# A ring of landed weight chunks, from eight slots to six

## The chip, the cores and the metric

The kernel runs on one core of one Trainium2 chip. The metric is the device time of one execution in microseconds (us). TensorE (PE in the profile) multiplies, VectorE (DVE), ScalarE (ACT) and GpSimd (POOL) do the elementwise work, and SyncE (SP) issues nearly all transfers from HBM. Each engine runs its own list of instructions; semaphores tie them together.

## The reference

One step of a diffusion backbone for 512 latent and 128 context tokens of width 1024, all in float32. A mixer (a gated recurrence and a retention group) comes first, then a mixture of 16 experts. It is this second part that the change touches:

```python
probs = jax.nn.softmax((h @ router_w).astype(jnp.float32), axis=-1)
gate, idx = lax.top_k(jnp.swapaxes(probs, 1, 2), cap)
xs = h[b_idx, idx]
hid = jax.nn.silu(jnp.einsum('becd,edf->becf', xs, wg)) * jnp.einsum('becd,edf->becf', xs, wu)
ye = jnp.einsum('becf,efd->becd', hid, wd) * gate[..., None].astype(h.dtype)
return jnp.zeros_like(h).at[b_idx, idx].add(ye)
```

Every expert takes its 64 best latent tokens and its 16 best context tokens, so 80 rows, and has three weight matrices (gate and up 1024 x 2048, down 2048 x 1024) of 8 MiB each. All 16 experts together are 384 MiB of weights, and each weight is used for 80 rows only.

## The kernel before

**Stages.** The prologue (modulation vectors, input projection, mixer, output projection, router) takes the first 490 us of the span. The experts follow, one after the other, and then a short tail that normalizes the sum of the expert outputs and writes the result.

**Chunks.** The weights of an expert come in 24 chunks of 1 MiB (128 partitions x 2048 float32 values), each with one transfer that SP issues (L300). A pass of the loop body uses them in this order, counted here as positions 0 to 23: positions 0 to 7 are four pairs of a gate and an up chunk for the second half of the hidden width; 8 to 11 are down chunks; 12 to 19 are four pairs of the next expert's first half; 20 to 23 are down chunks. TensorE uses a pair at once (`gate_up`: it waits for both chunks, runs 24 matmuls at L1047, L1049 and L1052, and then raises the semaphore `x_used` by 2) and a down chunk alone (`down`: 12 matmuls at L1064 and L1069, then `x_used` by 1). Between the pairs stand small transposes of the hidden rows (L1078) and of the next expert's gathered rows (L1033).

**The ring.** A landed chunk lies in a slot of `ring`. Slots 0 to 3 are the buffer `raw`, the others are regions of the buffer `arena` from column 8192 on, 2048 columns each. SP may issue the load of chunk n once the chunk that lay in its slot is used up, which `load` (L293) states as a wait on `x_used` for chunk n - RING. SP's list is in order, so a load that waits holds back all later ones.

**Indirect transfers.** At the end of each expert GpSimd issues a scatter that adds the 80 output rows to `f_rows` in HBM (L1572), and right after it a gather of the 80 rows of an expert to come (L1561). They go through a queue of their own on the same 16 DMA engines.

**Loops.** On SP the loop has one pass for each expert. On TensorE the first two passes and the last two are written out, and a loop of six turns with two passes each stands between them.

**The gain of the last norm.** `ffn_post` (512 KB) is loaded near the end of SP's list, into a slot that is free by then, and used by VectorE in `gate_row` (L1361) while the last down chunks are multiplied.

Of the kernel before, what the change touches and what calls it, by code (L numbers as in the profile page):

```python
# [25 lines left out]
D = 1024  # L26
# [11 lines left out]
NB = FF // 512  # L38
EPS = 1e-6

RAW, RING, WS = 4, 8, 3
CH = 2048


# [17 lines left out]
N_BODY = N_EXP + 8  # L62
N_RING = N_EXP + RAW
N_LAND = N_EXP + N_ADA
RING_SLOT = (0, 1, 2, 4, 5, 6, 7, 3)
DVE_COLS = 1536


# [11 lines left out]
def build(nc, x_ctx, x_lat, vectors, state_ret, ada_w, ada_b, norm_mix_post, norm_ffn_post, w_in, lru_wa, lru_wi,  # L80
# [27 lines left out]
    def region(at, *shape):  # L108
        n = 1
        for s in shape:  # L110
            n *= s
        v = arena[:, at:at + n]
        if len(shape) == 1:
            return v
        names = " ".join("abcd"[:len(shape)])
        return v.rearrange(f"p ({names}) -> p {names}", **{"abcd"[i]: shape[i] for i in range(len(shape))})
# [28 lines left out]
    ring = [raw[:, i, :] for i in range(RAW)] + [region(8192 + 2048 * i, CH) for i in range(RING - RAW)]  # L145
# [19 lines left out]
    xs = [xs_t[:, i, :].rearrange("p (k s) -> p k s", k=KT) for i in range(2)]  # L165

    g2_row = [region(5120, D), region(17408, D)]
    ffn_post = ring[RING_SLOT[(8 + N_BODY - N_RING) % RING]][:, 0:D]

    ident = const[:, C_ID:C_ID + P]  # L170
    zeta = const[:, C_ZETA:C_ZETA + 8].rearrange("p (h d) -> p h d", h=HEADS)
# [61 lines left out]
    def expert_source(e, kind, b, part):  # L233

        if kind == "d":
            w = exp_down[bass.ds(e, 1), b * 512:(b + 1) * 512, :].rearrange("o (p j) n -> p (o j) n", p=P)
            return w[:, 2 * part:2 * part + 2, :]
        w = {"g": exp_gate, "u": exp_up}[kind]
        w = w[bass.ds(e, 1), :, b * D:(b + 1) * D].rearrange("o (k p) n -> p (o k) n", p=P)
        return w[:, 2 * part:2 * part + 2, :]  # L240

    def body_chunks(last):

        def pair(b, nxt):

            return [(kind, b, part, nxt) for part in range(4) for kind in "gu"]

        def rows(b):

            return [("d", b, half, 0) for half in range(2)]  # L250

        if last:
            return pair(1, 0) + rows(0) + rows(1) + rows(2) + rows(3)
        return pair(1, 0) + rows(0) + rows(1) + pair(0, 1) + rows(2) + rows(3)
# [13 lines left out]
    def place(n):  # L268

        return PLACE["w", n] if n < N_EXP else N_LAND + n - N_EXP  # L270

    def landed(n):

        return ring[place(n) % RAW] if n < N_RING else ring[RING_SLOT[(n - N_RING) % RING]]

# [11 lines left out]
    def prologue_load(sp_e, p):  # L287
        if p >= RAW:
            slot_free(sp_e, *LANDING[p - RAW])
        sp_e.dma_start(ring[p % RAW].rearrange("p (k n) -> p k n", n=512), prologue_source(*LANDING[p])).then_inc(raw_in[p % RAW], 16)  # L290


    def load(sp_e, n, e, src, cols):  # L293
        before = n - RAW if n < N_RING + RAW - 1 else n - RING
        slot = place(n) % RAW if n < N_RING else RING_SLOT[(n - N_RING) % RING]
        if n < N_RING:
            slot_free(sp_e, *LANDING[place(n) - RAW])
        else:
            slot_free(sp_e, "w", before, e)
        sp_e.dma_start(landed(n).rearrange("p (k n) -> p k n", n=cols), src).then_inc(raw_in[slot], 16)  # L300
# [21 lines left out]
    def expert_landed(pe, n, e):  # L322
# [3 lines left out]
        else:  # L326
            slot, turn = RING_SLOT[(n - N_RING) % RING], (n - N_RING) // RING + 1
            pe.wait_ge(raw_in[slot], e * (16 * PER_E // RING) + 16 * (turn + (place(N_RING) // RAW if slot < RAW else 0)))
        return landed(n).rearrange("p (k n) -> p k n", n=D)

    def expert_used(eng, n, e):

        eng.wait_ge(x_used, e * PER_E + (n - N_EXP + 1))
# [28 lines left out]
    LAST = NEXP - 1  # L362
# [3 lines left out]
    @block.sync  # L366
    def _(sync):
        for p, who in enumerate(LANDING):
            prologue_load(sync, p)
            if who == ("w", 15):  # L370
                sync.wait_ge(ada_row, 10)
                sync.dma_start(mg1[2:3, :], ada_b[16:24, :].rearrange("(o a) b -> o (a b)", o=1)).then_inc(gbias1, 16)
            if who == ("w", 6):

                sync.wait_ge(gw_0, 2)
                for kind, w in ((0, lru_wa), (1, lru_wi)):
                    for par_h in range(2):
                        at = slice(64 * par_h, 64 * par_h + 64)
                        for d in range(2):
                            heads = w[d, par_h::2].rearrange("h i j -> i h j")  # L380
                            for i in range(2):
                                sync.dma_start(gw[i][at, :, kind, d, at], heads[:, 2 * i:2 * i + 2, :]).then_inc(gw_in, 16)
        def first_loads(some):
            for i in some:
                kind, b, part = FIRST_CHUNKS[i]
                load(sync, N_EXP + i, 0, expert_source(0, kind, b, part), D)

        first_loads((0,))
        sync.wait_ge(fz, 1)
        for t in range(TILES):  # L390
            sync.dma_start(f_rows[t * P:(t + 1) * P, :], zeros).then_inc(f_zero, 16)
        for t in range(TILES):
            sync.wait_ge(xn2_rd, t + 1)
            sync.dma_start(xn2_rows[t * P:(t + 1) * P, :], xn2[:, t, :]).then_inc(xn2_out, 16)

        first_loads(range(1, 7))
        sync.wait_ge(xn2_out, 16 * TILES)
        first_loads((7,))

        def body(e, last):  # L400
            for i, (kind, b, part, nxt) in enumerate(body_chunks(last)):
                load(sync, N_BODY + i, e, expert_source(e + nxt, kind, b, part), D)


        sync.wait_ge(xg_in, 16)
        sync.wait_ge(ada_row, 12)
        sync.dma_start(rows[2:3, :], ada_b[40:48, :].rearrange("(o a) b -> o (a b)", o=1)).then_inc(gbias2, 16)
        sync.wait_ge(f_zero, 16 * TILES)
        sync.wait_ge(x1_sq, TILES)
        sync.wait_ge(x1_rd, TILES)  # L410
        with sync.Fori(0, LAST) as e:
            sync.compute_val(e * (FF * D) * 4)
            body(e, False)
        body(LAST, True)

        expert_used(sync, N_BODY + 8, LAST)
        sync.dma_start(ffn_post, norm_ffn_post.partition_broadcast(P)).then_inc(post_in, 16)
        sync.wait_ge(gr_ev, 8)
        sync.wait_ge(f_add, 16 * NEXP)
        for t in range(TILES):  # L420
            sync.dma_start(facc[:, t, :], f_rows[t * P:(t + 1) * P, :]).then_inc(f_in[t], 16)

        sync.wait_ge(out_lru, 16)
        sync.wait_ge(out_ret, 16 * 2 * HEADS)
        sync.wait_ge(out_y, 16 * TILES)
# [1228 lines left out]
```

## Time and profile before

| | |
|---|---|
| median of 3 runs | 1634.28 us (1629.17 to 1634.35) |
| the profiled execution | 1634.74 us, of which the span from first to last instruction is 1632.9 us |
| TensorE busy | 1465.1 us, 90% of the span |
| VectorE, ScalarE, GpSimd busy | 24%, 18%, 8% |
| chain of work that ended last | PE 82%, DVE 7%, DMA 4%, ACT 3% |
| moved by DMA | 480.05 MB, 294 GB/s over the span; about 390 GB/s in the expert stage |
| issue to landing of a 1 MiB expert chunk | 8.1 to 10.9 us, medians of the groups |

The chain is the list of steps that set the end, followed back from the last instruction. A wait that is not on it costs nothing. The mean busy share hides that the stages have different limits, so the expert stage is read by itself below.

### The profile page before, as it was taken

To read this page: it belongs to the slowest core of one execution; us is meant where nothing else is said; L and a number is where in the kernel's file an instruction comes from. 1 tells how busy PE (TensorE), PEld (TensorE's weight loads), DVE (VectorE), ACT (ScalarE), POOL (GpSimd) and SP (SyncE) were. 2 spreads that over 40 slices of the span, in tenths; PEclk is the share of its full clock that TensorE was granted. 3 is DMA by queue.
4 is the path that set the end of the run, shared out by engine and by line. 5 is a ranking of instruction groups with operands and counts; after the bars stand their busy time and mean duration, and the time that the engine had idled before them with its cause. 6 is when DMAs were issued, how large, how long until landed. Compare 5 with 4: busy or idle time off the path is not lost.

```text
span 1632.9 us, 26566 instructions
## 1 busy us (share of the span) xinstructions
PE 1465.1 (90%) x11393; PEld 612.4 (38%) x11393; DVE 385.1 (24%) x706; ACT 297.1 (18%) x512; POOL 125.6 (8%) x80
## 2 busy tenths in 40 slices
PE   5799888768947999999999999999999999999990
PEld 2587666536822333333233233323323323333330
DVE  1536544332551111111111111111111211112113
ACT  2323444221410011110111101111010110101102
POOL 0412321110000000000000000000000000000000
PEclk9999899878958999999999999999999999999995
DMA  9321110464067999999999999999999999999963
GB/s 361 123 78 52 52 65 30 167 227 152 24 240 293 364 368 396 391 395 398 356 368 388 397 360 372 395 343 376 394 368 368 387 394 343 368 405 386 398 278 137
DMA packets 124287, 480.05 MB, mean 294 GB/s; under 512 B 11534, under 2 KB 13834, under 8 KB 107788
## 3 DMA queue, kind: packets, MB, share of 16 engines
q1 hardware_dynamic: 113796, 453.55, 72.4%
q0 software_dynamic: 3072, 10.49, 2.6%
q10 hardware_dynamic: 7304, 14.23, 2.5%
q8 instruction: 103, 1.69, 0.4%
q14 instruction: 12, 0.10, 0.0%
HBM read 464.59 MB, written 13.64 MB: 293 GB/s over the span
## 4 chain that ended last, share of the span: by engine, by line
PE 82%; DVE 7%; DMA 4%; ACT 3%; issue 2%; ACTq 0%; POOL 0%; SPq 0%; POOLq 0%; DVEq 0%
PE bank L1047 27%; PE bank L1052 14%; PE bank L1064 14%; PE bank L1069 7%; PE bank L358 3%; PE bank L359 3%; PE bank L360 3%; PE bank L1078 3%; DMA raw<-in_ada_w 2%; PE bank L749 1%; PE bank L799 1%; DVE arena L1274 1%; PE bank L881 1%; PE bank L1033 1%; PE bank L1049 1%
## 5 line engine op out<-in xcount | busy, mean ns | idle before, releaser
L1047 PE MATMUL bank<-arena,xs_t 128*32 128x512 f32 x992 | 245.0, 615 | 22.4 <-issue 18.5
L1047 PE MATMUL bank<-raw,xs_t 128*32 128x512 f32 x1056 | 252.8, 600 | 5.3 <-DMA raw<-in_exp_up 4.1
L1049 PE MATMUL bank<-arena,xs_t 128*32 128x512 f32 x1008 | 248.9, 616 | 0.0
L1049 PE MATMUL bank<-raw,xs_t 128*32 128x512 f32 x1040 | 248.6, 599 | 0.0
L1052 PE MATMUL bank<-raw,xs_t 128*16 128x512 f32 x1048 | 201.5, 596 | 0.0
L1052 PE MATMUL bank<-arena,xs_t 128*16 128x512 f32 x1000 | 198.0, 607 | 0.0
L1477 DVE SCALAR_TENSOR_TENSOR arena<-bank,gate,arena 64x512 f32<-64x512 f32 x64 | 48.3, 755 | 526.7 <-ACT arena L683 525.6
L1064 PE MATMUL bank<-arena 128*32 128x512 f32 x1024 | 122.0, 594 | 0.0
L1064 PE MATMUL bank<-raw,arena 128*32 128x512 f32 x1024 | 121.6, 592 | 0.0
L1047 PEld LDWEIGHTS bank<-arena,xs_t 128*32 128x32 f32 x992 | 57.0, 113 | 163.8 <-issue 156.6
L689 ACT COPY arena<-bank 128x320 f32<-128x320 f32 x64 | 27.4, 428 | 481.2 <-PE bank L1078 481.2
L1047 PEld LDWEIGHTS bank<-raw,xs_t 128*32 128x32 f32 x1056 | 58.0, 110 | 141.9 <-issue 136.6
L683 ACT ACTIVATE arena<-bank 64x512 f32<-64x512 f32 x64 | 37.7, 589 | 379.9 <-PE bank L1052 379.1
L1572 POOL DMA_INDIRECT f_rows<-arena,slot_tok x16 | 22.8, 1427 | 1069.0 <-ACT arena L710 1005.1
L1461 DVE TENSOR_TENSOR xs_t<-bank,aff 128x256 f32<-128x256 f32 x64 | 17.8, 320 | 296.1 <-PE bank L1033 296.1
L358 PE MATMUL bank<-w_lo,act_hi 128*128 128x512 f32 x192 | 77.6, 404 | 0.0
L359 PE MATMUL bank<-w_hi,act_lo 128*128 128x512 f32 x192 | 75.0, 391 | 0.0
L360 PE MATMUL bank<-w_hi,act_hi 128*128 128x512 f32 x192 | 74.9, 390 | 0.0
L1052 PEld LDWEIGHTS bank<-raw,xs_t 128*16 128x16 f32 x1048 | 42.4, 98 | 80.7 <-issue 80.7
L1052 PEld LDWEIGHTS bank<-arena,xs_t 128*16 128x16 f32 x1000 | 41.9, 99 | 80.6 <-issue 80.6
L1069 PE MATMUL bank<-raw,arena 128*16 128x512 f32 x512 | 66.6, 592 | 0.0
L1069 PE MATMUL bank<-arena 128*16 128x512 f32 x512 | 66.6, 592 | 0.0
(212 smaller groups left out, 1618.2 us busy)
## 6 DMA issues: line engine op xcount, KB each, us to landing
raw<-in_exp_gate SPq DMA_DIRECT2D x66, 1024.0 KB, 10.2
raw<-in_exp_up SPq DMA_DIRECT2D x65, 1024.0 KB, 10.6
arena<-in_exp_down SPq DMA_DIRECT2D x64, 1024.0 KB, 9.1
raw<-in_exp_down SPq DMA_DIRECT2D x64, 1024.0 KB, 8.1
arena<-in_exp_up SPq DMA_DIRECT2D x63, 1024.0 KB, 10.9
arena<-in_exp_gate SPq DMA_DIRECT2D x62, 1024.0 KB, 9.3
raw<-in_ada_w SPq DMA_DIRECT2D x24, 1024.0 KB, 9.3
raw<-in_w_in SPq DMA_DIRECT2D x12, 1024.0 KB, 5.5
```

Source lines behind the costliest of these rows:

```text
L358: nc.tensor.matmul(out, lh, rl, start=start, stop=False, **kw)
L359: nc.tensor.matmul(out, ll, rh, start=False, stop=False, **kw)
L360: return nc.tensor.matmul(out, lh, rh, start=False, stop=stop, **kw)
L683: nc.scalar.activation(sgl[64:128, b, :], psum[b][0:64, :], ACT.Silu).then_inc(sl_ev, 1)
L689: nc.scalar.copy(hidT[:, b % 2, :], psum[(6, 3)[b % 2]][:, 0:4 * SLOTS]).then_inc(ht_ev, 1)
L1047: mm(psum[b][32 * i:32 * i + 32, :], lat[i], g[:, j, c], start=first, stop=final)
L1049: mm(psum[b][64 + 32 * i:96 + 32 * i, :], lat[i], u[:, j, c], start=first, stop=final)
L1052: last = mm(psum[2][at + 32 * b:at + 32 * b + CAP_C, :], own, w[:, j, b * 512:(b + 1) * 512], start=first, stop=final)
L1064: mm(psum[4][64 * hf + 32 * i:64 * hf + 32 * i + 32, :], x[j][:, 32 * i:32 * i + 32], w[:, j, hf * 512:(hf + 1) * 512], start=first and j ...
L1069: last = mm(psum[5][at:at + CAP_C, :], x[j][:, CAP_L:SLOTS], w[:, j, hf * 512:(hf + 1) * 512], start=first, stop=final)
L1078: last = tr(psum[(6, 3)[b % 2]][:, j * SLOTS:(j + 1) * SLOTS], hb[:, j, :], ident[0:SLOTS, 0:SLOTS])
L1477: stt(hid[0:CAP_L, b, :], psum[b][64:128, :], gate[64:128, p:p + 1], sgl[64:128, b, :], ALU.mult, ALU.mult)
```

## The change

The ring gets six slots instead of eight, so two regions of `arena` (columns 12288 to 16383) are no longer used for chunks. The order of slots is shortened so that a pass of 24 chunks still goes round a whole number of times (four times six instead of three times eight). The gain of the last norm is put into one of the free regions and needs no wait on a chunk any more.

```diff
-RAW, RING, WS = 4, 8, 3
+RAW, RING, WS = 4, 6, 3
...
-RING_SLOT = (0, 1, 2, 4, 5, 6, 7, 3)
+RING_SLOT = (0, 1, 2, 4, 5, 3)
...
-    ffn_post = ring[RING_SLOT[(8 + N_BODY - N_RING) % RING]][:, 0:D]
+    ffn_post = region(12288, D)
...
-        expert_used(sync, N_BODY + 8, LAST)
         sync.dma_start(ffn_post, norm_ffn_post.partition_broadcast(P)).then_inc(post_in, 16)
```

The rule that changes with it, in `load`, stands unchanged in the code and takes RING from above:

```python
before = n - RAW if n < N_RING + RAW - 1 else n - RING
```

On SP, the last expert's loads and the load of the gain stand at the end of the list (`raw` is slots 0 to 3, `arena` the others; `in_exp_gate`, `in_exp_up` and `in_exp_down` are the weights). Before:

```order
L300 DMA arena<-in_exp_gate 128x2x1024 [waits expert_chunk_used]
L300 DMA arena<-in_exp_up 128x2x1024 [waits expert_chunk_used]
L300 DMA arena<-in_exp_gate 128x2x1024 [waits expert_chunk_used]
L300 DMA raw<-in_exp_up 128x2x1024 [waits expert_chunk_used]
...
L300 DMA arena<-in_exp_down 128x2048 [waits expert_chunk_used] x3
L300 DMA raw<-in_exp_down 128x2048 [waits expert_chunk_used] x4
L300 DMA arena<-in_exp_down 128x2048 [waits expert_chunk_used]
L417 DMA arena<-in_norm_ffn_post 128x1024 [waits expert_chunk_used]
```

And in the changed kernel:

```order
L300 DMA arena<-in_exp_gate 128x2x1024 [waits expert_chunk_used]
L300 DMA raw<-in_exp_up 128x2x1024 [waits expert_chunk_used]
L300 DMA raw<-in_exp_gate 128x2x1024 [waits expert_chunk_used]
L300 DMA raw<-in_exp_up 128x2x1024 [waits expert_chunk_used]
...
L300 DMA raw<-in_exp_down 128x2048 [waits expert_chunk_used] x3
L300 DMA arena<-in_exp_down 128x2048 [waits expert_chunk_used] x2
L300 DMA raw<-in_exp_down 128x2048 [waits expert_chunk_used] x3
L416 DMA arena<-in_norm_ffn_post 128x1024
```

The transfers are the same, in the same order, each with a wait on the same semaphore (`x_used`, printed as expert_chunk_used). Their targets are other slots, the value that each waits for is that of the chunk six back instead of eight, and the gain's load has lost its wait. No engine's instructions change places.

## Rows read from the trace of the kernel before

**Rows 1.** Busy time by stretch, two passes: us, engines' busy (count), PE clock, DMA share, GB/s

```profile
725.47:791.50 66.03, 66.03 (x600) 20.13 (x592) 9.72 (x20) 8.75 (x16) 2.33 (x2) 1.00 1.02 392
791.50:863.20 71.70, 67.94 (x605) 21.25 (x608) 9.72 (x20) 8.75 (x16) 2.33 (x2) 0.98 0.96 360
```

**Rows 2.** SP's waits, all: who waited for whom, total us, times, longest

```profile
SPq L300 <- PE bank L1052: 634.7, 128, 14.0
```

**Rows 3.** Line L300, its loads: us from issue to landing

```profile
DMA to landing us min/median/max: 4.9/10.0/17.5
```

**Rows 4.** SP in order of time, positions 1, 2, 3, 5, 6 and 7

```profile
578.72 0.38 SPq L300 DMA_DIRECT2D arena<-in_exp_up  x1
583.30 0.37 SPq L300 DMA_DIRECT2D arena<-in_exp_gate  x1
583.85 0.37 SPq L300 DMA_DIRECT2D raw<-in_exp_up  x1
...
588.32 0.37 SPq L300 DMA_DIRECT2D raw<-in_exp_up  x1
591.03 0.37 SPq L300 DMA_DIRECT2D raw<-in_exp_gate  x1
593.47 0.37 SPq L300 DMA_DIRECT2D arena<-in_exp_up  x1
```

**Rows 5.** SP later in the same pass: positions 9 and 15

```profile
599.22 5.79 SPq L300 DMA_DIRECT2D arena<-in_exp_down  x2
...
616.87 0.37 SPq L300 DMA_DIRECT2D arena<-in_exp_up  x1
```

**Rows 6.** L300's landing times: pairs issued from 578.1, 583.3, 544.6 and 550.3

```profile
DMA to landing us min/median/max: 5.8/7.2/8.7
...
DMA to landing us min/median/max: 6.7/8.4/10.1
...
DMA to landing us min/median/max: 5.3/6.8/8.2
...
DMA to landing us min/median/max: 6.4/8.1/9.8
```

**Rows 7.** The same for single chunks: issued at 588.32, 591.03 and 593.47

```profile
DMA to landing us min/median/max: 10.7/10.7/10.7
...
DMA to landing us min/median/max: 10.5/10.5/10.5
...
DMA to landing us min/median/max: 13.8/13.8/13.8
```

**Rows 8.** PE in order of time: first matmul on positions 0, 6 and 12

```profile
593.22 0.60 PE L1047 MATMUL bank<-arena,xs_t 128*32 128x512 f32 x2
...
610.76 0.62 PE L1047 MATMUL bank<-raw,xs_t 128*32 128x512 f32 x2
...
626.80 0.60 PE L1047 MATMUL bank<-raw,xs_t 128*32 128x512 f32 x2
```

**Rows 9.** POOL in order of time, in the same pass

```profile
596.67 1.47 POOL L1572 DMA_INDIRECT f_rows<-arena,slot_tok  x1 [104.76 <-ACT arena L710]
```

**Rows 10.** PE's waits, all: the loop line

```profile
PE bank L1047 <- issue: 18.5, 5, 3.8
```

**Rows 11.** PE at a loop turn, in order of time

```profile
795.26 0.62 PE L1047 MATMUL bank<-arena,xs_t 128*32 128x512 f32 x2 [3.76 <-issue]
```

**Rows 12.** Busy time by stretch in the prologue: an idle PE and what follows

```profile
131.24:134.00 2.76, 0.51 (x5) 0.54 (x5) 2.07 (x8) 0.00 (x0) 0.00 (x0) 1.00 0.00 0
134.00:137.41 3.41, 3.41 (x10) 2.67 (x9) 0.00 (x0) 0.63 (x2) 0.00 (x0) 0.50 0.00 0
```

**Rows 13.** The gain's load: its issue, and DVE's first use of it

```profile
1572.76 0.33 SPq L417 DMA_DIRECT2D arena<-in_norm_ffn_post  x1
...
1588.29 1.48 DVE L1361 TENSOR_TENSOR arena<-bank,arena 128x512 f32<-128x512 f32 x2 [14.32 <-PE bank L924]
```

**Rows 14.** DMA issues by line, median us to landing: the gain

```profile
arena<-in_norm_ffn_post SPq DMA_DIRECT2D x1, 512.0 KB, 8.1
```

## The prediction, made before the changed kernel ran

> **What bounds the kernel now.** I read the expert stage first, by stretches of one pass, because it is two thirds of the span. A pass of 66.03 us has TensorE busy for all 66.03 of them, at full clock; the DMA engines are busy throughout too, at 392 GB/s [rows 1]. Two resources that are both "full" can't both be the bound, so the second view is SP's waits: the loads spend 634.7 us waiting for the last matmul on a pair (L1052) alone [rows 2]. SP waits for TensorE, TensorE does not wait for chunks, so TensorE is the bound and the transfers are held back by the ring. The third view is how far ahead they are. A chunk takes 10.0 us from issue to landing in the median [rows 3], but that is mostly queueing: chunks issued at 588.32 and 591.03 landed 10.7 and 10.5 us later, so at 599.0 and 601.5 [rows 4, 7], 2.5 us apart. A full queue thus delivers a chunk in 2.5 us, while TensorE uses one in 66.03 / 24 = 2.75 us. DMA is the faster of the two by less than a tenth, which is why a small loss of its working time matters.
>
> One exception: at each of five loop turns TensorE idles 3.6 to 3.8 us with no wait that the profile shows [rows 10, 11], and the pass after it takes 71.70 us [rows 1].
>
> **The change, part by part.** *Fewer slots.* The load of position p waited for the use of p - 8 and now waits for p - 6. As long as TensorE keeps its times, a load is therefore issued exactly when the load two positions later is issued in the profile of before. That gives new issue times as rows: position 1 moves from 578.72 to 583.85, position 7 from 593.47 to 599.22, and position 13 to 616.87 [rows 4, 5]. TensorE wants these pairs at 593.22, 610.76 and 626.80 [rows 8]. So the second chunk of a pair has, from issue to use, 9.4 us at positions 0 and 1, 11.5 us at 6 and 7, and 9.9 us at 12 and 13. I count the other positions, whose pair or down chunk has a longer way to its use, at nothing; if one is late, it is by the tail of the same spread.
>
> What does the second chunk of a pair need when little is queued ahead of it? The trace of before has no kernel with six slots, but it has pairs issued into a short queue. Four of them took 8.7, 10.1, 8.2 and 9.8 us for their second chunk (the maximum of each row) [rows 6], 9.2 us in the mean. I take this mean, as the new queue holds about two chunks when a pair joins it, which is how those four stood; the ends are 8.2 and 10.1.
>
> Positions 6 and 7 have one thing more. The scatter goes out at 596.67 [rows 9], the gather behind it, and they share the engines. The chunk issued at 593.47 landed 13.8 us later, at 607.3, which is 5.8 us after the one before it instead of 2.5 [rows 4, 7]; so the indirect transfers take about 3.2 us of DMA time in each pass. TensorE does not feel it now, since 607.3 is still 3.5 us before 610.76. With six slots, 9.2 + 3.2 = 12.4 us stand against 11.5: the pair is 0.9 us late. There are 15 such passes. Five follow a loop turn, where TensorE's pause also puts the load of positions 6 and 7 later while the scatter starts by the pass before; there the two meet less, and I count nothing. Ten times 0.9 is 9 us.
>
> Positions 0 and 1: 9.2 against 9.4, on time in the mean, but with a spread of a microsecond either way; 0.2 us in each of 15 passes, 3 us. Positions 12 and 13: 9.2 against 9.9, one of the four rows (10.1) is over it, by 0.2; 1 us in all. **Sum: 13 us.** With the least latency, 8.2 (11.4 with the indirect transfers), nothing is late anywhere: 0 us. With the greatest, 10.1 (13.3), the places lose 1.8, 0.7 and 0.2 us in each of 15 passes: 41 us.
>
> A rule of the Trainium skill speaks against any loss. "DMA: Bandwidth & Descriptors", section "Anatomy of one DMA", fits a transfer (of its software path) with about 2.0 us plus its bytes at 436 GB/s. For 1 MiB that is an estimate of 4.4 us, 6.8 us for the second of two, and 10.0 us with the indirect transfers, below all three allowances, so the sum would be 0. This trace does not agree: the shortest landing is 4.9 us [rows 3] and the second chunks take 8.2 to 10.1 [rows 6].
>
> What waits behind a late pair: TensorE's list is in order, so hid transposes, the next pair and its release of slots all shift. The next loads shift by the same amount, which keeps the distances above; a stall is paid once and not again. ScalarE, VectorE and GpSimd wait for TensorE in this stage and have room (9.72, 8.75 and 2.33 us busy in a pass [rows 1]).
>
> *The other slot order and the free regions* move no instruction and cost nothing: transfers of the same size to other columns of the same buffers.
>
> *The gain's load* loses its wait but stands behind all chunk loads on SP. The last chunk load now waits for the chunk six back, two uses later, so the gain goes out about 3 us after 1572.76, near 1576. It took 8.1 us [rows 13, 14], so it is there by about 1584; VectorE wants it at 1588.29, and waits for a matmul there. Cost nothing. Were that cover gone, VectorE's four products would slide toward the scatter of the last expert, and each microsecond would count.
>
> *The prologue and the first eight chunks* keep their four-deep start, since those loads wait by RAW and not by RING, except one whose new wait is met before its turn comes.
>
> **The rivals.** *No change*: the second chunks come in 8.2 to 8.7 us and the indirect transfers overlap with time in which DMA would otherwise idle. For it: two of four rows. Against it: two others and the 3.2 us. Time 1634.
>
> *The clock falls with the stalls.* In the prologue a stretch of 2.76 us in which TensorE worked 0.51 us was followed by 3.41 us at half the clock [rows 12]. A loop turn costs 71.70 - 66.03 = 5.67 us, 3.76 of it idle, so the half clock behind it costs 1.9 us [rows 1, 11]. If stalls of a pair reach about 2 us, each may cost 1.9 us more. With half of 15 passes, 13 + 8 x 1.9 = 28 us, so 1662; with the greatest latencies and every pass, 41 + 28 = 69 us, so 1703. Against it: the stalls worked out above are mostly under 1.8 us.
>
> *DMA becomes the bound.* In the pair issued at 583.30 and 583.85 the second chunk landed 4.0 us after the first, not 2.5 [rows 4, 6]. If every pair ran like that (say 3.7), a pass would need 8 x (3.7 + 2.5) + 8 x 2.5 + 3.2 = 72.8 us of DMA. Ten passes would lose 6.8 us and the five after loop turns 1.1: 74 us, 1708. It decides once the mean of a pair is over about 5.4 us. Against it: when TensorE has to wait, four chunks can be in the queue, and then they land 2.5 us apart. The same page of the Trainium skill, section "Bandwidth", gives about 358 GB/s from HBM to a core; by it 25.2 MB would take 70.3 us in a pass. The 392 GB/s and 66.03 us of before do not agree with it.
>
> *Faster.* The loop turns cost 5 x 5.67 us. If TensorE's instructions come there through the DMA engines and so behind queued chunks, fewer queued chunks shorten the idle; where it falls below the 2 us or so at which the clock held, it returns about 1.7 + 1.9 us a turn, 18 us in all, 1616 without stalls. Against it: nothing shows that the queue is what the idle waits for, and the four other slots are still being filled then.
>
> **How the numbers follow.** The sum of 13 us goes onto the profiled execution, 1634.74, so 1647.7; that execution is 0.46 above the median, so 1647 us. Chances: stalls of 5 to 27 us 0.52; no change 0.19; the clock with the stalls 0.14; DMA as the bound 0.10; faster 0.05. The range is 1633 (no loss) to 1680 (the 41 us bound and some of the clock); it leaves out faster, most of DMA as the bound and the end of the clock's case. The likeliest case alone has 1639 to 1661. A difference under 0.3%, 5 us, can't be told from none: faster 0.05, same 0.19, slower 0.76.
>
> **What would show it.** Right: a row in which TensorE waits at L1047 for a DMA of a gate or up chunk, some 10 to 30 times, 0.2 to 2 us each, most at positions 6 and 7; median landing down to 8 or 9 us; passes of 66 to 68 us. Wrong: passes of 66.03 us as before (then the latencies in a short queue were taken too long), or a clock below 1.00 in passes that hold no loop turn, or DMA busy all the time with passes of 70 us and more. VectorE's wait at L1361 naming a DMA would show the gain's load mis-sized.

## The result, and the profile after

The changed kernel is slower: median 1651.97 us of 4 runs (1649.05 to 1664.14) against 1633.45 us of 4 runs of the kernel before (1629.17 to 1634.35). The ratio is 1.0134, 95% interval 1.0088 to 1.018. The forecast was 1647 us, so its sum of 13 us stands against 18.5 us. The profiled execution took 1664.14 us, 12 us above the median of its own kernel; its rows show where the time goes, and their sizes belong to this execution. Line numbers from the gain's load on are one lower than before (L1047 is now L1046, L1052 is L1051).

The page: the span, and the chain of work that ended last. DMA had 4% of the chain before and has 16% now.

```profile
span 1662.3 us, 26590 instructions
...
PE 70%; DMA 16%; DVE 7%; ACT 3%; issue 3%; SPq 0%; POOL 0%; ACTq 0%; POOLq 0%; DVEq 0%
```

Waits in the changed kernel: SP's for the last matmul of a pair, and TensorE's at the first matmul of a pair (who waited for whom, total us, times, longest).

```profile
SPq L300 <- PE bank L1051: 663.7, 128, 14.6
...
PE bank L1046 <- issue: 19.4, 5, 4.0
PE bank L1046 <- DMA arena<-in_exp_up: 11.7, 8, 1.6
PE bank L1046 <- DMA raw<-in_exp_up: 10.5, 12, 3.7
```

The first row answers to [rows 2]: SP still waits for TensorE. New is that TensorE also waits for up chunks, 20 times, 22.2 us together. One of these, 3.7 us, is the third pair of the first loads, ahead of all passes, where the kernel before waits as well (4.1 us); 19 waits with 18.5 us stand in the passes. Sorted by position, from TensorE's rows in order of time: position 4 has eight waits (11.7 us), position 0 seven (4.7 us), position 12 three (1.7 us), position 6 one (0.4 us). All lie in ten passes; the five passes that begin with a loop turn have none.

Two passes of the changed kernel, by stretches as in [rows 1]:

```profile
731.11:799.50 68.39, 66.59 (x600) 21.10 (x600) 9.72 (x20) 8.75 (x16) 2.33 (x2) 1.00 1.00 376
799.50:872.40 72.90, 68.87 (x601) 20.73 (x600) 9.72 (x20) 8.75 (x16) 2.34 (x2) 0.95 0.95 355
```

An ordinary pass grew from 66.03 to 68.39 us, and TensorE is no longer busy for all of it; a pass with a loop turn from 71.70 to 72.90. The first of them read in detail: SP's issues of positions 0, 1, 4, 5 and 6 in order of time.

```profile
721.00 0.38 SPq L300 DMA_DIRECT2D arena<-in_exp_gate  x1
721.57 0.38 SPq L300 DMA_DIRECT2D raw<-in_exp_up  x1
...
728.73 0.37 SPq L300 DMA_DIRECT2D raw<-in_exp_gate  x1
731.17 0.37 SPq L300 DMA_DIRECT2D arena<-in_exp_up  x1
736.75 0.37 SPq L300 DMA_DIRECT2D arena<-in_exp_gate  x1
```

GpSimd in the same pass, the scatter and the gather behind it:

```profile
734.86 1.42 POOL L1571 DMA_INDIRECT f_rows<-arena,slot_tok  x1 [64.55 <-issue]
736.58 0.91 POOL L1560 DMA_INDIRECT arena<-xn_rows,slot_tok  x1 [0.30 <-issue]
```

L300's time from issue to landing: over all loads, then positions 0 and 1, position 4, and position 5 of this pass.

```profile
DMA to landing us min/median/max: 4.9/9.4/14.9
...
DMA to landing us min/median/max: 5.9/7.8/9.6
...
DMA to landing us min/median/max: 10.3/10.3/10.3
...
DMA to landing us min/median/max: 13.1/13.1/13.1
```

And TensorE, in order of time, at the pairs on positions 4 and 12:

```profile
744.34 0.62 PE L1046 MATMUL bank<-raw,xs_t 128*32 128x512 f32 x2 [1.22 <-DMA arena<-in_exp_up]
...
766.84 0.62 PE L1046 MATMUL bank<-arena,xs_t 128*32 128x512 f32 x2 [0.49 <-DMA raw<-in_exp_up]
```

Position 4, issued at 728.73, landed at 739.0; position 5, issued at 731.17, landed at 744.3, so 5.3 us later instead of the 2.5 us of a full queue. The scatter and gather went between them. In all 15 passes of either profiled execution one chunk lands 4.0 to 5.9 us behind the one before it at this place: position 7 in the kernel before, position 5 in the changed one, each time the last chunk issued ahead of the scatter. TensorE was ready for the pair at 744.34 - 1.22 = 743.12 and waited until 744.34. In the kernel before it was position 7 that the indirect transfers held up, landing 5.8 us behind position 6 [rows 4, 7], and it had 3.5 us to spare.

### The profile page after: what moved, and what is told of

Same layout as the page of the kernel before. It is cut to its first block, busy times and chain, and to the rows that moved or that the text cites. A ratio compares the mean times of both kernels' runs of the same rounds, so it can differ in the third digit from the quotient of the medians.

```text
span 1662.3 us, 26590 instructions
## 1 busy us (share of the span) xinstructions
PE 1476.1 (89%) x11393; PEld 616.9 (37%) x11393; DVE 385.0 (23%) x706; ACT 297.1 (18%) x512; POOL 125.7 (8%) x80
## 4 chain that ended last, share of the span: by engine, by line
PE 70%; DMA 16%; DVE 7%; ACT 3%; issue 3%; SPq 0%; POOL 0%; ACTq 0%; POOLq 0%; DVEq 0%
PE bank L1046 23%; PE bank L1051 12%; PE bank L1063 10%; DMA arena<-in_exp_up 7%; DMA raw<-in_exp_up 5%; PE bank L1068 5%; PE bank L358 3%; PE bank L359 3%; PE bank L360 3%; DMA raw<-in_ada_w 2%; PE bank L1077 2%; PE bank L748 1%; PE bank L798 1%; DVE arena L1273 1%; PE bank L1032 1%
## 5 line engine op out<-in xcount | busy, mean ns | idle before, releaser
L1048 PE MATMUL bank<-raw,xs_t 128*32 128x512 f32 x1536 | 377.1, 613 | 0.0
L1051 PE MATMUL bank<-raw,xs_t 128*16 128x512 f32 x1296 | 272.9, 608 | 0.0
L1046 PE MATMUL bank<-arena,xs_t 128*32 128x512 f32 x992 | 244.7, 614 | 30.2 <-issue 19.4
L1046 PE MATMUL bank<-raw,xs_t 128*32 128x512 f32 x1056 | 256.1, 606 | 16.7 <-DMA arena<-in_exp_up 11.7
L1051 PE MATMUL bank<-arena,xs_t 128*16 128x512 f32 x752 | 199.9, 610 | 0.0
L1063 PE MATMUL bank<-raw,arena 128*32 128x512 f32 x1536 | 182.9, 593 | 0.0
L1046 PEld LDWEIGHTS bank<-arena,xs_t 128*32 128x32 f32 x992 | 58.3, 113 | 183.8 <-issue 168.9
L1048 PE MATMUL bank<-arena,xs_t 128*32 128x512 f32 x512 | 123.3, 603 | 0.0
L1046 PEld LDWEIGHTS bank<-raw,xs_t 128*32 128x32 f32 x1056 | 57.4, 111 | 148.1 <-issue 132.6
L1051 PEld LDWEIGHTS bank<-raw,xs_t 128*16 128x16 f32 x1296 | 57.2, 99 | 122.0 <-issue 122.0
L1068 PE MATMUL bank<-raw,arena 128*16 128x512 f32 x768 | 100.1, 592 | 0.0
L1063 PEld LDWEIGHTS bank<-raw,arena 128*32 128x32 f32 x1536 | 48.6, 110 | 107.5 <-issue 106.1
L1048 PEld LDWEIGHTS bank<-raw,xs_t 128*32 128x32 f32 x1536 | 85.4, 112 | 0.0
L1063 PE MATMUL bank<-arena 128*32 128x512 f32 x512 | 60.8, 592 | 0.0
```

The source lines that it names most:

```text
L1046: mm(psum[b][32 * i:32 * i + 32, :], lat[i], g[:, j, c], start=first, stop=final)
L1048: mm(psum[b][64 + 32 * i:96 + 32 * i, :], lat[i], u[:, j, c], start=first, stop=final)
L1051: last = mm(psum[2][at + 32 * b:at + 32 * b + CAP_C, :], own, w[:, j, b * 512:(b + 1) * 512], start=first, stop=final)
L1063: mm(psum[4][64 * hf + 32 * i:64 * hf + 32 * i + 32, :], x[j][:, 32 * i:32 * i + 32], w[:, j, hf * 512:(hf + 1) * 512], start=first and j ...
L1068: last = mm(psum[5][at:at + CAP_C, :], x[j][:, CAP_L:SLOTS], w[:, j, hf * 512:(hf + 1) * 512], start=first, stop=final)
```

## The experiments

The theory after the result (A): all of the loss comes from one number, the chunk whose use a load waits for. A rival (B): the other slots, or the gain's load, matter. A second rival (C) concerns the size: each chunk of distance costs about the same, so that seven would already show a part. Each ratio below is to the kernel before, run on the same chip, with its 95% interval.

**Eight slots, but each load waits six back.** One edit to the kernel before, in `load`; two of the eight slots then hold nothing useful.

```diff
-        before = n - RAW if n < N_RING + RAW - 1 else n - RING
+        before = n - RAW if n < N_RING + RAW - 1 else n - 6
```

> Eight slots, with their places of before, but each load waits for the chunk six back instead of eight. Theory A (a load goes out two positions later, and issue to landing then is longer than the way to its use): the loss of the change comes back whole, 1645 to 1664 us, with some 20 waits of TensorE for an up chunk at positions 0, 4 and 12 (about 1.3 us each at 4). Theory B (the loss comes from where the six slots lie, or from the gain's load): 1634 us and no such waits.

Measured: 1657.38 us, 1.0146 (1.0118 to 1.0175). TensorE's waits:

```profile
PE bank L1047 <- DMA raw<-in_exp_up: 19.1, 18, 4.0
PE bank L1047 <- DMA arena<-in_exp_up: 4.4, 8, 0.9
```

Without the start's 4.0 that is 19.5 us, at the same places as in the changed kernel: position 0 eight times (4.4 us), 4 ten times (12.1), 12 seven times (3.0). The slots and the gain's load are those of before here, so the wait value alone carries the loss. Theory A holds, B falls.

**The same with seven, and with five.** `n - 7` and `n - 5` in that line.

> Eight slots, each load waits for the chunk seven back. Theory A: of a pair only the up chunk goes out later, by one release; position 5 gets 605.05 - 591.03 = 14.0 us where it takes 13 to 14, position 1 gets 593.22 - 583.30 = 9.9 us where it takes 9 to 10; so 0 to 5 us in all, 1634 to 1639. If the loss grew in proportion to the slots (theory C): half of that of six, about 1643.

Measured: 1633.59 us, 1.0003 (0.9989 to 1.0016). Only the start's wait is left:

```profile
PE bank L1047 <- DMA raw<-in_exp_up: 3.9, 1, 3.9
```

> Eight slots, each load waits for the chunk five back. Theory A: the up chunk of a pair in a row of pairs goes out one pair ahead, about 5.7 us before its use, where a chunk needs at least 5 and mostly 7 to 9; most pairs then wait 0.5 to 3 us, and where the scatter comes longer: 1700 to 1760 us, and half clock appears in passes without a loop turn. In proportion (theory C): about 1661. Theory B: 1634.

Measured: 1781.47 us, 1.0894 (1.0859 to 1.0929), above what was expected.

```profile
PE bank L1047 <- DMA raw<-in_exp_up: 67.0, 37, 3.9
PE bank L1047 <- DMA arena<-in_exp_up: 52.1, 22, 4.3
PE bank L1047 <- issue: 8.4, 2, 4.3
```

So 0 us at seven, 18 to 24 at six, 148 at five. Rival C falls: nothing is lost until the distance to the use falls under what a transfer needs, and from there the loss grows fast. With five, TensorE waits at positions 12 and 18 in all 15 passes and at position 0 in 13 of them, elsewhere now and then, and never at positions 2 and 14; positions 16 and 18 did not wait before.

**The scatter made small.** The scatter adds 16 of the 80 rows, so output rows of the other 64 are left out of the sum; on the changed kernel, and as a control on the kernel before.

```diff
-                f_rows[:, :], bass.IndirectOffsetOnAxis(ap=slot_tok[0:SLOTS, e:e + 1], axis=0), ye[0:SLOTS, :], None,
+                f_rows[:, :], bass.IndirectOffsetOnAxis(ap=slot_tok[0:16, e:e + 1], axis=0), ye[0:16, :], None,
```

> The changed kernel, but the scatter of each expert adds 16 rows instead of 80 (the other 64 rows are left out of the sum); the gather stays whole. Theory A: the waits at position 4 shrink to a few tenths, since about two thirds of 3.2 us of DMA time go; 9 to 15 us of the loss come back, half clock after position 4 too: 1636 to 1645. Rival (the short queue alone makes position 4 late): 1650 to 1654.

> Eight slots, the scatter of each expert adds 16 rows instead of 80 (the other 64 are left out of the sum): the control to the run with six slots. Theory A (with eight slots TensorE feels no transfer): 1630 to 1635 us, no wait for a chunk. Rival (the scatter costs time with any ring): some 10 us less, 1623.

Measured: with six slots 1645.65 us, 1.0063 (1.0043 to 1.0083), just above what was expected; with eight 1630.97, 0.999 (0.9976 to 1.0003). The waits with six slots:

```profile
PE bank L1046 <- DMA raw<-in_exp_up: 7.7, 10, 3.9
PE bank L1046 <- DMA arena<-in_exp_up: 5.6, 9, 1.1
```

Position 4 now waits nine times, but 5.6 us in all instead of 11.7. So the 64 rows that are left out make half of its lateness, and the same traffic costs nothing with eight slots, where there is room for it. What is left at position 4 is the rest of the indirect transfers and the short queue.

**The gather sent earlier.** On the changed kernel GpSimd gathers two experts ahead, so the gather no longer follows the scatter.

```diff
         gather_rows(0)
+        gather_rows(1)
         for e in range(NEXP):
-            if e < LAST:
-                gather_rows(e + 1)
+            if e + 2 <= LAST:
+                gather_rows(e + 2)
             scatter_rows(e)
```

> Six slots, whole scatter, but GpSimd issues the gather of expert e + 2 ahead of the scatter of expert e instead of behind it, so it runs in the middle of the pass. Theory A (what passes while position 5 is loaded makes it late): the waits at position 4 fall by the gather's part, from 1.3 us to about 0.7 us, and a part comes back at position 12, which has 0.7 us to spare or less: 1642 to 1650 us. Rival (only the scatter's adding of rows in HBM hurts): 1652.

Measured: 1648.69 us, 1.0095 (1.0072 to 1.0118). One of its six executions took 8310.73 us, five times the others, and why is not known; the ratio leaves it out, and the median without it is 1647.0. First GpSimd in one pass (the gather is now 26 us behind the scatter); then TensorE in order of time at position 14, behind that gather; then the landing of position 14's first chunk, issued at 617.10; then TensorE's waits:

```profile
594.12 1.47 POOL L1571 DMA_INDIRECT f_rows<-arena,slot_tok  x1 [40.26 <-ACT arena L709]
620.17 0.91 POOL L1560 DMA_INDIRECT arena<-xn_rows,slot_tok  x1 [24.58 <-PE bank L1032]
```

```profile
632.10 0.62 PE L1046 MATMUL bank<-raw,xs_t 128*32 128x512 f32 x2 [1.11 <-DMA raw<-in_exp_up]
```

```profile
DMA to landing us min/median/max: 12.3/12.3/12.3
```

```profile
PE bank L1046 <- DMA raw<-in_exp_up: 15.6, 19, 3.8
```

The waits at position 4 are gone altogether. In their place stand 14 at position 14 (10.0 us), where there was none; four others, three of them at position 0, make 1.8 us. The lateness goes where the indirect transfers go: this shows that position 4 has no weakness of its own. Which chunk is held up is another matter here: position 15 is the last issued ahead of the gather (619.53 against 620.17), but it is position 14 that lands late, at 629.4, 4.5 us behind position 13, and 15 follows 2.6 us later. That is so in all 14 passes with such a gather. Splitting the two leaves less to wait for, but not nothing.

**The loop on TensorE written out.** The prediction's rival on the faster side spoke of the loop turns, and the claim that the passes behind a turn are sheltered rested on them. Both kernels were run without the turns:

```diff
-        with pe.Fori(2, LAST - 1, 2) as e:
-            body(e, 0, False)
-            body(e + 1, 1, False)
+        for e in range(2, LAST - 1):
+            body(e, e % 2, False)
```

> Eight slots, TensorE's six loop turns written out, so its list has no branch in the expert stage. If each of the five turns costs its 3.8 us of idle and 1.9 us of half clock: 1634 - 5 x 5.7 = 1606 us, without new waits for chunks; the DMA engines then have no pause to catch up in, so the least room at position 7 may fall from 2.7 us to about 2. If TensorE's instructions then arrive too slowly: 1634 or more.

Measured with eight slots: 1602.68 us, 0.982 (0.9801 to 0.984), the fastest kernel of this study. A pass, by stretch:

```profile
700.00:766.03 66.03, 66.03 (x608) 20.39 (x600) 9.72 (x20) 8.75 (x16) 2.33 (x2) 1.00 1.02 394
```

The pass takes 66.03 us as before, none has a turn, and the waits have no "issue" row for L1047 any more. Five turns at the 5.67 us of the prediction are 28 us; 30 were gained.

> The changed kernel with TensorE's loop turns written out. Theory A with the shielding that I claimed (the five passes that follow a turn have no late position 4): without turns all passes lose about 2.4 us instead of 10 of 15, so the loss of six slots against eight grows from 18 to 25 to 36 us: 1631 to 1642 us. If the turns shield nothing: 1606 + 18 = 1624.

Measured with six slots: 1690.36 us, 1.0373 (1.0336 to 1.041), far above what was expected. TensorE's waits, and its first matmuls on positions 0, 4 and 12 of one pass:

```profile
PE bank L1046 <- DMA raw<-in_exp_up: 60.8, 32, 4.3
PE bank L1046 <- DMA arena<-in_exp_up: 14.7, 10, 2.0
```

```profile
808.78 0.62 PE L1046 MATMUL bank<-arena,xs_t 128*32 128x512 f32 x2 [2.08 <-DMA raw<-in_exp_up]
...
822.31 0.62 PE L1046 MATMUL bank<-raw,xs_t 128*32 128x512 f32 x2 [1.62 <-DMA arena<-in_exp_up]
...
845.41 0.62 PE L1046 MATMUL bank<-arena,xs_t 128*32 128x512 f32 x2 [1.16 <-DMA raw<-in_exp_up]
```

The same pass by stretch, and L300's landing times for its positions 0 and 1, issued at 796.59 and 797.16:

```profile
808.78:880.40 71.62, 66.52 (x600) 21.08 (x601) 9.85 (x21) 8.99 (x17) 2.33 (x2) 1.00 0.98 362
```

```profile
DMA to landing us min/median/max: 8.2/9.9/11.5
```

Here all passes lose: position 0 fifteen times (33.6 us), 12 fifteen times (22.3), 4 ten times (14.7). The pair at positions 0 and 1 landed at 804.8 and 808.7, 3.9 us apart; in the pass of the changed kernel shown above the two came at 5.9 and 9.6 us from issue, so just in time. The DMA engines are busy for 0.98 of the pass and deliver 362 GB/s, where with eight slots they are busy for 1.02 and deliver 394. So six slots cost 18.5 us with the loop and 88 us without it. The five passes behind a turn lose nothing with the loop and 24 us here, so there the turns' pauses had been covering for the short ring. But the ten passes that lose 18.5 us in the changed kernel lose 46 us here, and three of them, passes 1 to 3 (counted from 0), come before the first turn. TensorE's waits in these three, changed kernel first, then written out:

```profile
PE bank L1046 <- DMA arena<-in_exp_up: 2.7, 2, 1.5
PE bank L1046 <- DMA raw<-in_exp_up: 1.4, 3, 0.5
...
PE bank L1046 <- DMA raw<-in_exp_up: 10.1, 6, 2.7
PE bank L1046 <- DMA arena<-in_exp_up: 4.0, 3, 2.0
```

That is 4.1 against 14.1 us (and 7.2 against 16.8 with eight slots that wait six back). A pause that has not come yet can't have covered for anything, so the missing pauses are only a part of the 88 us; what else in the written-out program makes pairs land later, no run here shows.

**Which part of the change acts without the turns.** The kernel before, written out, with loads that wait six and seven back:

> TensorE's loop written out, eight slots with their places, each load waits for the chunk six back. Theory A (the release rule alone, with no pause of TensorE in which the queue fills): like six slots with the loop written out, 1680 to 1706 us, late pairs at positions 0, 4 and 12 of nearly every pass. Theory B (six slots' places or code in that kernel cost the 88 us): 1603 to 1625 us.

> TensorE's loop written out, eight slots, each load waits for the chunk seven back. Theory A, with room counted from the written-out kernel with eight slots (least 3 to 4 us at position 7 and 4 to 5 at positions 1, 3 and 13): a release of one use earlier takes 2.7 us, so nothing or a few tenths is late: 1603 to 1610 us. If the loop turns' pauses are what makes seven enough: 1615 us and more.

Measured: six back 1697.45 us, 1.0409 (1.0371 to 1.0446); seven back 1604.81, 0.9825 (0.9803 to 0.9846). The waits with seven back:

```profile
PE bank L1047 <- DMA raw<-in_exp_up: 4.7, 2, 4.3
PE bank L1047 <- DMA arena<-in_exp_up: 1.2, 3, 0.5
```

Again the wait value carries all of it, and the edge lies between seven and six; at seven, four small waits (1.6 us) show that it is near.

**What makes the pair behind the down chunks late.** Two tries on the written-out kernel with six slots. First the small scatter (same lines as above, 64 rows left out), then down chunks read as two rows of 4 KB for each partition instead of one of 8 KB, which changes which weights meet which hidden values:

```diff
-            w = exp_down[...].rearrange("o (p j) n -> p (o j) n", p=P)
+            w = exp_down[...].rearrange("o (j p) n -> p (o j) n", p=P)
```

> Six slots, TensorE's loop written out, the scatter of each expert adds 16 rows instead of 80 (64 rows left out of the sum). Theory A1 (the late pairs at positions 0 and 12 follow from the scatter's lateness, carried on from pass to pass): most of the 88 us come back, 1610 to 1640. Theory A2 (the pair that follows the down chunks is slow by itself in a short queue, about 4 us a chunk): only the waits at position 4 go, some 15 to 20 us: 1665 to 1680.

> Six slots, TensorE's loop written out, and the down chunks are read as two rows of 4 KB for each partition, 512 KB apart, as gate and up chunks are read in rows of 4 KB, instead of one piece of 8 KB; the rows of the down matrix so meet other rows of the hidden values, and the result is another one. If the pair that follows down chunks is slow because the engines go over from pieces of 8 KB to pieces of 4 KB: the waits at positions 0 and 12 mostly go, 1620 to 1650 us. If it is slow for another reason: 1680 to 1700.

Measured: 1679.85 us, 1.0273 (1.0246 to 1.03), and 1682.09 us, 1.0308 (1.0282 to 1.0335). The waits with the small scatter, then with the other rows:

```profile
PE bank L1046 <- DMA raw<-in_exp_up: 58.6, 32, 4.3
PE bank L1046 <- DMA arena<-in_exp_up: 4.3, 5, 2.1
```

```profile
PE bank L1046 <- DMA raw<-in_exp_up: 46.5, 31, 4.0
PE bank L1046 <- DMA arena<-in_exp_up: 19.6, 12, 2.8
```

The small scatter takes 10 us from position 4 (4.3 left of 14.7) and next to nothing from position 0 (33.4 of 33.6) or 12 (20.5 of 22.3), in an execution that is 9 us above its median: most of the scatter's traffic gone, those are as late as ever. The shape of the down rows takes 12 us from position 0 and gives 5 back at position 4; it is not the main cause either. Why a pair that follows down chunks lands 4 us apart in a short queue stays open.

## Why the prediction was right, and where its steps were not

**The release rule** was the right mechanism: each load goes out two positions later, and the second chunk of a pair is then late by about a microsecond. The eight slots with a wait six back show that it is the whole of the loss.

**The step that failed in place is "Positions 6 and 7 have one thing more".** It added the indirect transfers to position 7, because position 7 felt them before. But in both kernels the chunk that is held up is the last one issued ahead of the scatter, and the change moves the issues and not the scatter. The rows were there: the new issue time of position 7 was put at 599.22, after the scatter at 596.67, and that of position 5 at 593.47, just before it [rows 4, 5, 9]. Position 5 should have been the one. Its room is about the same (731.17 to 743.12 is 11.95 us, against 11.5), so the place was wrong and the sum was hardly touched: that the rooms are alike was luck. Position 5 took 13.1 us where 9.2 + 3.2 = 12.4 were assumed. The 9.2 was too small for it: position 4, just ahead and not held up, took 10.3 already, since three chunks (positions 1 to 3) and not about two were on their way when it was issued; the indirect transfers then added 2.8 (5.3 less 2.5), not 3.2.

**The sum of 13 us was mis-sized.** Its three terms were 9, 3 and 1 us; the profiled execution has 11.7 (1.5 us, not 0.9, in eight passes, not ten), 4.7 and 1.7, and 0.4 at position 6. The upper bound of 41 us counted 15 passes at positions 6 and 7 where the sum counts ten. The mean latency of the four sample pairs, 9.2 us, was a little short: position 1 took 9.6 in the pass shown, and 9.4 were allowed; the median landing fell to 9.4, not to 8 or 9. The estimate by the Trainium skill's page "DMA: Bandwidth & Descriptors", section "Anatomy of one DMA", which gave no loss, is not borne out: position 1 took 9.6 us against its 6.8, position 5 13.1 against its 10.0. That the median moved by 18.5 us, as much as the waits of one execution, is partly chance, since that execution is 12 us above the median. Against the profiled execution of before it lost 29.4 us: 18.5 in waits, 3.4 in two stretches at half clock (next), 1.2 before the experts begin, 0.9 in the turns (19.4 against 18.5), some 3 in longer half-clock stretches at the start and the turns; some 2 I can't place.

**Nothing behind a loop turn** was right: those five passes have no wait. But the reason given, that loads and scatter meet less there, is not it: position 5 took 12.7 to 13.5 us in them, hardly less than where TensorE waited (13.1 to 14.9). It had 17 to 18.5 us from issue to use instead of 12 to 13.5, because the turn's idle time and the half clock come in between. In the pass that begins at 799.50 it was issued at 799.56, landed 13.1 us later, and its pair was used at 818.01.

**The rival "the clock falls with the stalls"** happened in small. After one stall of 1.53 us at position 4 the granted clock fell to 1.2 GHz for 3.42 us:

```profile
1024.98:1027.34 2.36, 0.84 (x8) 0.29 (x12) 0.00 (x0) 0.43 (x1) 0.00 (x0) 1.00 1.02 347
1027.34:1030.76 3.42, 3.42 (x20) 0.82 (x16) 0.00 (x0) 0.00 (x0) 0.00 (x0) 0.50 1.04 424
```

Half of it, 1.7 us, is lost. It came twice; stalls of 1.42 and 1.59 us elsewhere were followed by full clock. The price of 1.9 us was about right, but two cases are no 28 us. The length of one stall doesn't settle it: full clock followed the stall of 2.08 us shown for the written-out kernel with six slots (1.00 over the pass behind it). Half clock in passes without a turn was on the prediction's list of signs against its likeliest case.

**The rival "DMA becomes the bound"** was wrong for the changed kernel, whose SP still waits 663.7 us for pairs, more than before; its pass of 68.39 us is just over the 66 to 68 named for the likeliest case. The written-out kernel with six slots comes near its number, 71.62 us a pass where 72.8 were forecast, but not by its mechanism. The forecast had every pair land 3.7 us apart; there only the pairs at positions 0, 4 and 12 do (4.1, 4.0 and 4.3 us in the mean of passes 1 to 14), and the other five land 2.5 to 2.8 us apart, as the argument against the rival said. And SP waits for pairs still longer than with the loop:

```profile
SPq L300 <- PE bank L1051: 692.1, 128, 14.1
```

So TensorE and the loads wait for each other in turn, and that the two pass times are alike is luck. "DMA: Bandwidth & Descriptors" of the Trainium skill, section "Bandwidth", gives about 358 GB/s from HBM to a core. The 362 GB/s of that kernel agree with it; the 394 of the eight slots, written out, do not, so the figure doesn't explain why one is slower than the other.

**The rival "faster"**, shorter turns, was wrong: they idle 19.4 us instead of 18.5.

**The gain's load** cost nothing, as predicted. Issue, landing and first use:

```profile
1605.33 0.43 SPq L416 DMA_DIRECT2D arena<-in_norm_ffn_post  x1
```

```profile
arena<-in_norm_ffn_post SPq DMA_DIRECT2D x1, 512.0 KB, 9.7
```

```profile
1617.91 1.48 DVE L1360 TENSOR_TENSOR arena<-bank,arena 128x512 f32<-128x512 f32 x2 [14.32 <-PE bank L923]
```

It was there at 1615.0, 2.9 us before VectorE's product, which waits for a matmul still; issue to use shrank from 15.5 us [rows 13] to 12.6, the 3 us of the prediction.

## What to carry to other kernels

A prefetch ring is deep enough when the time from a slot's release to the new chunk's use exceeds the issue-to-landing time in the short queue that this depth makes, with whatever else passes through the DMA engines just then; above that edge depth is worth nothing (seven equals eight), below it passes lose at the tight places (six costs 1.3%, five 9%). Side traffic is charged to a chunk that is queued when it comes (the last one issued ahead of the scatter, the last but one ahead of the early gather), so when issues shift, look again for which chunk that is. And what a short ring costs depends on the rest of the kernel: writing out TensorE's loop gained 30 us with eight slots and lost 38 with six, so such changes are to be measured together. The turns' pauses account for that in the passes right behind them; for the rest the cause is open.

## What the runs showed of the hardware beyond this

TensorE's loop turn is dear: 3.6 to 3.8 us idle with no wait shown, and 1.9 us lost to half clock behind it [rows 1, 10, 11]. Written out, the idle is gone, and the queue that the page calls instruction carries fewer packets: the row of the kernel before, which is that of the changed one too, then that of the written-out one with eight slots.

```profile
q8 instruction: 103, 1.69, 0.4%
```

```profile
q8 instruction: 90, 1.47, 0.4%
```

"Runtime: NRT & Kernel Launch" of the Trainium skill, section "Instruction fetch mechanics", says that a taken branch to a place outside the fetched window has to wait for a transfer of its instructions, and that this is one reason why kernels prefer to be unrolled in full where possible. The 13 packets and the idle time that went together agree with it; that the one is the cause of the other, no run here shows by itself.
